# Other orders of small products, loads and router inputs ahead of a mixture of experts

## What was changed

- **Start.** The two position tables are loaded by SyncE ahead of x. VectorE adds positions before it stores the vectors; ScalarE loads the root's table early, does the SiLU of the condition after the norm's root and scales one of the five tiles. The turns of x are split: the last four of eight k-tiles first, the others after two modulation steps, and modulated straight from PSUM.
- **Middle.** Attention of two tiles and the gate rows follow projection u; the spatial mixing and the first tile's attention output go between the tiles of projection sv. The mixing multiplication waits per tile. Attention outputs' state products come after all heads' score products.
- **Router.** The router takes x itself, and the norm's factor is applied to the logits. The bias is summed once for both kinds of token and then spread.
- **End.** The last two modulation products, the prompt's attention output and turn move into the loop over tiles or just behind it; the gate rows of the experts are made in two parts. `ada` chunk 11 is loaded into slot 0 with the trunk's loads; the first expert's chunks 3 to 5 use slots 0, 1, 2.
- **Experts.** The last up step runs parts 0 and 1 of both products before part 2.

```diff
+            sp.dma_start(pos_c, pos_col).then_inc(pos_loaded, 16)
+            sp.dma_start(pos_r, pos_row).then_inc(pos_loaded, 16)
             for t in range(ST):
                 sp.dma_start(x[:, t, :], sample_x[:, t, :]).then_inc(x_loaded[t], 16)
             sp.dma_start(x[:, ST, :], prompt_x).then_inc(x_loaded[ST], 16)
...
-            for n, ((name, col), slot) in enumerate(TRUNK_CHUNKS[:-1]):
+            for n, ((name, col), slot) in enumerate(TRUNK_CHUNKS):
...
             wait_filled(sp, JOB["o", TILES - 1])
             sp.wait_ge(o_ready, TILES)
             for m in range(RING):
-                if m == 3:
-                    wait_trunk_chunk_read(sp, CHUNK_OF["out", 0])
-                    sp.dma_start(chunk(CHUNK_SLOT[CHUNK_OF[ADA[11]]]).rearrange("p (k n) -> p k n", k=KT), ada_k[:, :, 5632:6144])\
-                        .then_inc(slot_loaded[CHUNK_SLOT[CHUNK_OF[ADA[11]]]], 16)
                 if m >= 3:
                     wait_trunk_chunk_read(sp, chunk_before(EXPERT_SLOT[m], len(TRUNK_CHUNKS)))
                 load_expert_chunk(m, 0)
...
 
-EXPERT_SLOT = [3, 4, 5, 2, 0, 1]
+EXPERT_SLOT = [3, 4, 5, 0, 1, 2]
...
-            pe.wait_ge(xn_ready, TILES)
-            for kt in range(KT):
+            def turn_x(kt):
                 n = JOB["xT", kt]
                 wait_bank_free(pe, n)
                 for t in range(ST):
                     mm = nc.tensor.transpose(bank(n)[:, t * P:(t + 1) * P], xn[:, t, kt * P:(kt + 1) * P], ident)
                 filled(mm, n)
+
+            pe.wait_ge(xn_ready, TILES)
+            for kt in LATE_KT:
+                turn_x(kt)
             for half in range(2):
                 n = JOB["xTp", half]
                 wait_bank_free(pe, n)
...
                 filled(mm, n)
             ada_product(2)
             ada_turn(0)
+            for kt in FIRST_KT:
+                turn_x(kt)
             ada_turn(2)
 
             def wait_modulated(kt):
-                pe.wait_ge(hs_dve if kt % 2 else hs_act, kt // 2 + 1)
+                if kt in FIRST_KT:
+                    wait_stored(pe, JOB["xT", kt])
+                else:
+                    pe.wait_ge(hs_dve if kt % 2 else hs_act, kt // 2 - 1)
 
             def qk_sample(m, kt):
                 return nc.tensor.matmul(bank(JOB["qkS", m]), w[:, kt, m * P:(m + 1) * P], hT[:, kt, 0:SAMPLE],
...
-            project("u", COL_U)
-            ada_turn_by_row(6)
-            ada_product(7)
-            project("sv", COL_SV)
-            ada_turn_by_row(7)
-            ada_product(8)
-            ada_product(9)
...
+            def mix_channels(t):
+                n = JOB["mix", t]
+                pe.wait_ge(sgu_vn_ready, t + 1)
+                wait_bank_free(pe, n)
+                for gr in range(GROUPS):
+                    mm = nc.tensor.matmul(bank(n)[:, gr * P:(gr + 1) * P], wsT[:, gr, :],
+                                          s_vn(t)[:, gr * P:(gr + 1) * P], start=True, stop=True)
+                filled(mm, n)
+
+            project("u", COL_U)
+            pe.wait_ge(qe_ready, 1)
+            pe.wait_ge(ke_ready, 1)
+            attention(0)
+            attention(1)
+            pe.wait_ge(mod_summed, 6)
+            gate_rows("g1", GATE1, range(4))
+            ada_turn_by_row(6)
+            ada_product(7)
+            wait_stored(pe, JOB["wsT",])
+            project("sv", COL_SV, range(0, 2))
+            mix_channels(0)
+            pe.wait_ge(fin_ready, 1)
+            gla_out(0)
+            for t in range(2, TILES):
+                project("sv", COL_SV, [t])
+                mix_channels(t - 1)
+            ada_turn_by_row(7)
+            ada_product(8)
+            ada_product(9)
+
+            mix_channels(ST)
+            ada_turn_by_row(8)
+            ada_turn_by_row(9)
+
...
             def route_turn(t):
-                pe.wait_ge(xn2_ready, t + 1)
+                pe.wait_ge(x1_ready, t + 1)
                 for half in range(2):
                     n = JOB["hT", t, half]
                     wait_bank_free(pe, n)
                     for j in range(4):
                         kt = 4 * half + j
-                        mm = nc.tensor.transpose(bank(n)[:, j * P:(j + 1) * P], by_row(xn2[:, t, :])[:, kt, :], ident)
+                        mm = nc.tensor.transpose(bank(n)[:, j * P:(j + 1) * P], by_row(x[:, t, :])[:, kt, :], ident)
...
+            def route_bias_sums():
+
+                n = JOB["bias_two",]
+                wait_bank_free(pe, n)
+                for kt in range(KT):
+                    mm = nc.tensor.matmul(bank(n)[0:2, 0:EXPERTS], mod[:, SHIFT2 + kt, 0:2], router[:, kt, :], start=(kt == 0), stop=(kt == KT - 1))
+                filled(mm, n)
+
             def route_bias():
 
+                wait_stored(pe, JOB["bias_two",])
                 n = JOB["bias",]
                 wait_bank_free(pe, n)
                 for w in range(2):
-                    for kt in range(KT):
-                        mm = nc.tensor.matmul(bank(n)[:, w * EXPERTS:(w + 1) * EXPERTS], mod[:, SHIFT2 + kt, w:w + 1].to_broadcast([P, P]),
-                                              router[:, kt, :], start=(kt == 0), stop=(kt == KT - 1))
+                    mm = nc.tensor.matmul(bank(n)[:, w * EXPERTS:(w + 1) * EXPERTS], ident[0:2, w:w + 1].to_broadcast([2, P]), bias_two,
+                                          start=True, stop=True)
                 filled(mm, n)
 
-            for t in range(TILES + 1):
+            pe.wait_ge(mod_summed, 8)
+            pe.wait_ge(router_loaded, 16)
+            route_bias_sums()
+            mix_turn(0)
+            route_bias()
+            for t in range(2, TILES + 1):
                 if t < TILES:
                     attention(t)
-                if 1 <= t <= ST:
-                    gla_out(t - 1)
-                if t == 1:
-                    pe.wait_ge(mod_summed, 6)
-                    gate_rows("g1", GATE1)
-                if t == 2:
-                    pe.wait_ge(mod_summed, 8)
-                    pe.wait_ge(router_loaded, 16)
-                    route_bias()
-                if t >= 2:
-                    mix_out(t - 2, 0)
-                if 1 <= t <= ST:
-                    mix_turn(t - 1)
+                gla_out(t - 1)
+                mix_out(t - 2, 0)
+                if t == 3:
+                    ada_product(10)
+                if t == 4:
+                    ada_turn(10)
+                mix_turn(t - 1)
                 if t >= 3:
                     route_turn(t - 3)
-                if t >= 2:
-                    mix_out(t - 2, 1)
+                mix_out(t - 2, 1)
                 if t == 3:
                     pe.wait_ge(router_amp_ready, 1)
                 if t >= 3:
                     route(t - 3)
-            gla_out(ST)
             route_turn(ST - 1)
+            ada_product(11)
             route(ST - 1)
-            mix_turn(ST)
             pe.wait_ge(probs_ready, 1)
             n = JOB["pS",]
             wait_bank_free(pe, n)
...
             filled(mm, n)
             mix_out(ST, 0)
             mix_out(ST, 1)
-            ada_product(10)
-            ada_product(11)
-            ada_turn(10)
-            ada_turn(11)
+            pe.wait_ge(mod_summed, 11)
+            gate_rows("g2", GATE2, (0, 2))
             pe.wait_ge(top_rows_ready, 1)
             n = JOB["slotsS",]
             wait_bank_free(pe, n)
             filled(nc.tensor.transpose(bank(n)[:, 0:EXPERTS], top_rows[:, 0, :], ident[0:EXPERTS, 0:EXPERTS]), n)
+            ada_turn(11)
             pe.wait_ge(mod_summed, 12)
-            gate_rows("g2", GATE2)
+            gate_rows("g2", GATE2, (1, 3))
 
             pe.wait_ge(gathered, 16)
             for half in range(2):
...
-                for which in range(2):
-                    w = up_chunk(which, KT // 2 - 1)
-                    for part in range(PARTS):
-                        for kt in (KT - 2, KT - 1):
-                            up(which, part, kt, w)
+                w_last = [None, None]
+                for part, which in [(part, which) for which in range(2) for part in range(PARTS - 1)] + [(PARTS - 1, 0), (PARTS - 1, 1)]:
+                    if part == 0:
+                        w_last[which] = up_chunk(which, KT // 2 - 1)
+                    for kt in (KT - 2, KT - 1):
+                        up(which, part, kt, w_last[which])
                 wait_role_free(pe, "Y_A", expert)
...
-            act.dma_start(pos_r, pos_row).then_inc(pos_loaded, 16)
-            act.dma_start(pos_c, pos_col).then_inc(pos_loaded, 16)
             for row, src in vec_sources:
                 act.dma_start(vec_rows[row:row + src.shape[0], 0:src.shape[1]], src).then_inc(vecs_loaded, 16)
             act.dma_start(vec_rows[V_BA:V_BA + HEADS, DK:P], ba_b.rearrange("a (h n) -> (a h) n", n=DK)).then_inc(vecs_loaded, 16)
-            wait_stored(act, JOB["vec",])
             act.wait_ge(silu_c_zeroed, 1)
```

(129 more changed lines are left out.)

229 lines of the change are left out of this document (115 added, 114 removed).

## What the kernel has to compute

```python
def trunk_layer(x, mod, ...):
    shift1, scale1, gate1, shift2, scale2, gate2 = jnp.split(mod[:, None, :], 6, axis=-1)
    h = rmsnorm(x, norm1_w) * (1.0 + scale1) + shift1
    p = jnp.matmul(h, w_in)                        # q, k, v, g, low-rank decays, u, sv
    ...
    o_f, s_f = gla_chunked(q, k, v, la_f, s0_f)    # gated linear attention, chunks of 64
    o_b, s_b = gla_chunked(flip(q), flip(k), flip(v), flip(la_b), s0_b)
    o = rmsnorm(o_f + flip(o_b), gla_norm_w) * silu(g)
    s = sgu_chunked(u, sv, ...)                    # gelu(u) * (ws @ rmsnorm(gelu(sv)) + bs)
    x = x + gate1 * jnp.matmul(concatenate([o, s]), w_out)
    h2 = rmsnorm(x, norm2_w) * (1.0 + scale2) + shift2
    return x + gate2 * ec_moe(h2, router_w, w1, w3, w2), s_f, s_b

def ec_moe(x, router_w, w1, w3, w2):               # 16 experts, each takes its top tokens
    probs = softmax(x @ router_w)
    gates, idx = lax.top_k(probs.T, cap)           # cap: 64 of the sample, 16 of the prompt
    xe = x[idx]
    h = silu(xe @ w1) * (xe @ w3)
    return zeros_like(x).at[idx].add((h @ w2) * gates)
```

## The kernel as it stood

| what | value |
|---|---|
| median of 3 runs | 1439.09 us (1436.16 to 1441.29) |
| the profiled execution's own time | 1439.81 us |
| its span in the profile | 1438.0 us |
| TensorE (PE) busy | 1378.7 us, 96% |
| VectorE (DVE) busy | 383.0 us, 27% |
| ScalarE (ACT) busy | 163.1 us, 11% |
| share of the chain of waits that is PE | 93% |
| experts' up products (L1035), 6144 records, busy | 664.4 us |
| experts' down products (L1051, L1062), busy | 233.1 and 120.0 us |
| bytes moved | 470.56 MB, mean 327 GB/s |

### One profiled run, no edit

The page is one execution under the profiler, slowest core; times in us unless marked ns, Lnnn a source line. Parts: engine busy times, 40 slices in busy tenths (PEclk is TensorE's granted clock), DMA queues, the critical chain, the costliest instruction groups (busy, mean ns, idle before and its releaser), DMA issues.

```text
span 1438.0 us, 24229 instructions
## 1 busy us (share of the span) xinstructions
PE 1378.7 (96%) x10891; PEld 565.4 (39%) x10891; DVE 383.0 (27%) x704; ACT 163.1 (11%) x263; POOL 93.3 (6%) x98
## 2 busy tenths in 40 slices
PE   5899999999979999999999999999999999999995
PEld 2354544755533333333333333333333333333331
DVE  2115152533632121303212130321213122120314
ACT  3263323211120000000000000000000000000011
POOL 0200000000001100001000010100001010000000
PEclk8899999999889999999999999999999999999998
DMA  9432312501666999999999999999999999999993
GB/s 357 162 125 101 98 49 111 183 30 59 245 245 259 416 426 419 427 421 416 430 417 427 420 427 421 417 430 416 426 422 426 419 416 430 418 427 419 404 406 123
DMA packets 57773, 470.56 MB, mean 327 GB/s; under 512 B 5317, under 2 KB 7186, under 8 KB 33162
## 3 DMA queue, kind: packets, MB, share of 16 engines
q1 hardware_dynamic: 50816, 451.36, 75.5%
q0 software_dynamic: 6016, 18.17, 4.2%
q10 hardware_dynamic: 906, 0.52, 0.1%
HBM read 456.66 MB, written 13.37 MB: 327 GB/s over the span
## 4 chain that ended last, share of the span: by engine, by line
PE 93%; DVE 3%; DMA 2%; issue 1%; ACT 1%; POOLq 0%; ACTq 0%; POOL 0%; DVEq 0%
PE psum L1035 45%; PE psum L1051 15%; PE psum L685 10%; PE psum L1062 8%; PE psum L898 5%; PE psum L729 2%; PE psum L654 1%; DMA both<-xn_dram,both 1%; PE psum L927 1%; DMA ring<-in_ada_w_dram 1%; PE psum L872 1%; PE psum L876 1%; PE psum L760 0%; PE psum L699 0%; DMA ring<-in_pos_col_dram 0%
## 5 line engine op out<-in xcount | busy, mean ns | idle before, releaser
L1035 PE MATMUL psum<-ring,both 128*32 128x512 f32 x6144 | 664.4, 593 | 0.8 <-DVE both L1747 0.8
L1035 PEld LDWEIGHTS psum<-ring,both 128*32 128x32 f32 x6144 | 238.7, 110 | 419.4 <-issue 416.1
L1051 PE MATMUL psum<-ring,both 128*32 128x512 f32 x2048 | 233.1, 593 | 5.6 <-issue 4.6
L1791 DVE TENSOR_TENSOR both<-both,psum 128x512 f32<-128x512 f32 x48 | 50.3, 1048 | 553.8 <-PE psum L1035 553.8
L685 PE MATMUL psum<-ring,feat 128*128 128x512 f32 x320 | 138.3, 593 | 0.0
L1051 PEld LDWEIGHTS psum<-ring,both 128*32 128x32 f32 x2048 | 78.5, 110 | 150.1 <-issue 150.1
L1334 ACT ACTIVATE both<-psum 128x512 f32<-128x512 f32 x48 | 28.7, 597 | 943.7 <-PE psum L1035 878.5
L1062 PE MATMUL psum<-ring,both 128*32 128x512 f32 x1024 | 120.0, 592 | 0.0
L685 PEld LDWEIGHTS psum<-ring,feat 128*128 128x128 f32 x320 | 60.5, 190 | 76.4 <-issue 76.3
L600 POOL DMA_INDIRECT both<-xn_dram,both x45 | 49.4, 1099 | 578.5 <-DVE both L1802 569.1
L898 PE MATMUL psum<-ring,both 128*128 128x512 f32 x160 | 74.6, 622 | 0.0
(11 more groups left out here) (233 smaller groups left out, 600.7 us busy)
## 6 DMA issues: line engine op xcount, KB each, us to landing
ring<-in_exp_w_dram SPq DMA_DIRECT2D x192, 2048.0 KB, 17.4
ring<-in_ada_w_dram SPq DMA_DIRECT2D x12, 2048.0 KB, 11.4
ring<-in_w_in_dram SPq DMA_DIRECT2D x4, 2048.0 KB, 12.5
ring<-in_w_out_dram SPq DMA_DIRECT2D x2, 2048.0 KB, 9.0
acc_dram<-x POOLq DMA_DIRECT2D x5, 512.0 KB, 2.9
xn_dram<-feat POOLq DMA_DIRECT2D x5, 512.0 KB, 3.0
x<-acc_dram SPq DMA_DIRECT2D x5, 512.0 KB, 14.8
out_dram<-feat SPq DMA_DIRECT2D x5, 512.0 KB, 2.9
```

The lines of the kernel that those rows point to most:

```text
L1035: mm = nc.tensor.matmul(role_bank(role)[f4 * PART:(f4 + 1) * PART, :], xe[:, kt, part * PART:(part + 1) * PART], w[:, kt % 2, f4 * 512:(f4 ...
L1051: mm = nc.tensor.matmul(role_bank("Y_A")[at:at + PART, :], h[:, c, part * PART:(part + 1) * PART], w[:, f, half * 512:(half + 1) * 512], s ...
L1791: role_stored(nc.vector.tensor_tensor(h_rows[:, part, :].rearrange("p (c a) -> p a c", a=PART), silu_h[:, part % 2, :].rearrange("p (a c) ...
```

## Timing with the edit

New time over old: 0.9729, so faster.

The kernel after takes 1400.49 us (median of 4 runs, 1399.78 to 1400.79) against 1439.95 us before: ratio 0.9729, 95% interval 0.971 to 0.9749, some 39.5 us. The forecast was 1419 us, half of that gain.

The account below looks back on a forecast made before the run. The prediction took TensorE to bound the kernel, busy for 96% of the span. Start 6, middle 6 and end 8 us summed to 20 us, 1439 to 1419 us, range 1409 to 1429.

Parts of the forecast that it names:

- the other orders of the experts' up steps ... add nothing I can count: Experts' loop: the reordered up steps, like the gate rows, were given no gain, as TensorE shows almost no gap there.
- The way to slower that the prediction gave: Experts: w1 chunk freed later, w3 chunk needed sooner; about 3.5 us in each of 16 experts, 1475 us; slower 0.03.
- frees little on TensorE: Router in the middle: reading x directly shortens each tile's chain but frees little on TensorE; no separate size.
- The start, term of 6 us: Start: shorter TensorE waits for position tables (8.78 us) and normalised x (8.06 us), estimated at 6 us gained.
- that product, moved behind the wait: Start: the first modulation product, until now hidden ahead of the wait for x, counts against the gain; no separate size.
- The middle, term of 6 us: Middle: half the router bias's products go (about 1.7 us), slow stretches and waits shrink (4 us); together about 6 us.
- The 4 us that the prediction gave for slow stretches and waits: Middle: small products placed among projections, whose waits are covered, save 4 us of slow stretches and waits.
- The end, term of 8 us: End, probabilities' transpose to gathered rows: sooner slot transpose and shorter gather, less moved work; net 8 us gained.
- the prediction took 1 us off for them: End: the moved products are still paid for earlier, partly in gaps; 1 us lost.
- 5 us were forecast: End: with two modulation products and two turns gone, the slot transpose comes about 5 us sooner after the probabilities.
- 4 us less were forecast: End: slots to gathered rows, 12.0 us before, perhaps 4 us less, as more first-expert loads have landed when the gather issues.

## Review

### Why the prediction was wrong

It had the sign and the engine right: TensorE's path sets the end, and the gain was taken off that path, by waits that went and by products that took less time. It gave 20 us, and 39.5 us were measured. Most of the missing 20 us lie at two places: the loop over the experts gained 8.2 us where nothing was forecast, and the start gained 13.6 us where 6 us were forecast. There is no single cause of the gain; four parts carry most of it, each measured alone: the start (9.6 us faster when added alone to the kernel before), the router fed by x (8.7 us lost when its turns wait again for the normalised rows), the order of the parts in the experts' last up step (8.1 us lost when it alone is put back) and the attention outputs' order (5.6 us faster when added alone). Their sum is 32.0 us. The first and last were added to the kernel before and the other two taken from the kernel after, so the sum is a guide; each of the latter two is uncertain by about 1 us, as the kernel after was not run again beside them.

- **The step that failed most plainly: "the other orders of the experts' up steps ... add nothing I can count".** The prediction looked there for waits for loads, found none, and took the experts as almost without gaps. The trace before did show a gap: TensorE sat idle 0.3 us ahead of the down products fourteen times, put down to "issue", and twice with VectorE's transpose named. It was a wait for that transpose, of the second 32-slot part, which ended at 526.82 us in one expert, 0.10 us ahead of the down products. From start to start it cost 0.55 us (62.34 against 61.79 us per expert); fifteen times 0.55 us are 8.25 us, and 8.2 us were gained behind the first expert's up products. With the old order put back alone the gaps came back. The way to slower that the prediction gave, TensorE waiting for loads since the last w1 chunk is freed later and the last w3 chunk needed sooner, happened once: in the first expert TensorE waits 1.39 us for weights right ahead of that w3 chunk's first product, and with the old order its products show no such wait. Further on no wait for loads stands between two experts.

- **The router: "frees little on TensorE".** At the first three tiles that is so: their turns show no wait even when they are made to wait again. But at the last sample tile and at the prompt's tile nothing hides the chain of square, mean, root and scaling. With the turns waiting for it again, TensorE waits 2.80 and 2.96 us, and the kernel takes 1409.23 us. In the kernel before the prompt's wait was covered by the gather's. When the first expert's late loads were held until the gather had landed, TensorE's wait for the gather fell from 7.59 to 1.65 us, and a wait of 2.29 us for the prompt's rows appeared. So a part of either gain shows only when both are made.

- **The attention outputs' order was in the diff's description and was not priced at all.** Five tiles at 4.0 us became 3.0 us; alone it is worth 5.6 us. In the kernel before, 128x128 and 128x64 tile shapes alternate by head, at 1.02 us a head; with the shapes in two blocks a tile takes 1.0 us less. The Trainium skill, "TensorEngine Tiling (Array Packing)", Key Properties, says that changing the tiling mode, as opposed to the tile, drains TensorE. The 1.0 us a tile is in line with it; no row shows the draining itself.

- **The start, term of 6 us: mis-sized.** In the traces it is 13.6 us up to the second half of the q/k products: 5.0 us from the tables (8.78 to 3.83 us), 4.5 us from there to the first turn of x, and 4.2 us because the turns and the first q/k products run faster. The 32 turns took 6.61 us before, at a granted clock of 0.55 after TensorE had stood idle 8 us; after, with a modulation product ahead of them, the two groups take 2.74 and 1.91 us. The prediction counted that product, moved behind the wait, as a cost only; that its place is what let the turns run faster is read from the rows and was not tried by itself. Added alone, the start brought 9.6 us, since that program then spent 251 to 266 us at the 1.2 GHz level (granted clock 0.50) and gave some 5 us back there.

- **The middle, term of 6 us: the main reason wrong.** Up to the first output product 4.8 us were gained, and from there to the transpose of the probabilities 2.9 us more, net of 4.4 us of products moved there from the end. The 4 us that the prediction gave for slow stretches and waits did not come from placing small products among projections: putting them back behind the projection left the time the same within 1 us (1400.88 us against 1400.49 us). What the traces show instead is the bias, 3.75 us of products that became 0.55 and 1.03 us, the first 16 output products behind it, which fell from 8.81 to 7.13 us with either placing, the attention outputs' order, and the waits. That the shorter bias sped up those output products was not tried alone.

- **The end, term of 8 us: the right mechanism, its parts mis-sized both ways.** The stretch became 10.5 us shorter, but 4.4 us of that are modulation products and a turn that are now paid ahead of it, where the prediction took 1 us off for them; net are some 6 us. The slot transpose comes 3.3 us sooner after the probabilities (5 us were forecast), and from slots to gathered rows it takes 5.2 us in place of 12.0 (4 us less were forecast). Together that is 10.1 us where 9 us were forecast, two errors that offset each other, so the nearness is luck. Before, the chain ran over the last modulation chunk (9.23 us, loaded only once an output chunk had been read) and then over the gather (10.19 us, beside 6 MB of expert weights). After, top-k ends last and the gather takes 3.69 us. That the neighbours made the gather slow is shown: with only those loads held back until it had landed, it took 4.2 us. The Trainium skill, "DMA: Bandwidth & Descriptors", Issuing engines are not separate DMA queues, says that transfers started by different engines run on the same 16 DMA engines and interleave; the 10.2 against 4.2 us agree.

### What to carry to other kernels

An idle of 0.3 us put down to "issue" in a loop deserves a look at every engine's timeline at that instant: if another engine's instruction ends just before it each time, it is a wait, and the order of two products can remove it. When a chain has two waits one behind the other, price both together, since taking only the later-ending one uncovers the other. Group products by the part of TensorE's array that they use, and when a product is moved into a wait, read from the rows whether what follows it then takes less time.

### What the runs showed of the hardware

A 0.33 us gap between two streams of products cost 0.55 us in the period of the loop. In the same 20 us of small products the granted clock was 0.91 in the kernel before (265 to 285 us) and 0.59 (251 to 271 us) with the new start alone, whose order there was the same and which only reached it 14 us earlier; 5 us hung on that, and no run here explains it. In the second of these the clock fell to 0.50, the 1.2 GHz level, at 250 to 251 us, after 50 us in which TensorE was shown as busy throughout. The granted clock's column read 1.00 from 17.4 to 21.0 us in the kernel after, while 16 records of a modulation product took 3.64 us, which take 1.92 us from 24.50 us on; there the durations show a slowness that the column does not, and no run here says why.
